# ScalarE's table sets loaded by hand in a two-layer fp32 decoder trunk

## The diff under test

Twelve table loads are written by hand. As the program runs through two layers they are: one of the exp-and-ln set at the start, and one more in layer 1; per layer one of the silu set after the last exponential of the attention, one of the exp-and-tanh set ahead of `decays(0)`, one of the silu set ahead of the z gates, one of the exp-and-tanh set ahead of the cross attention's queries; one of the silu set ahead of the dense FFN, and one ahead of the first expert pair. No table load is placed automatically any more. The two one-element Silu activations on `silu_one`, one ahead of the first expert pair and one at the head of the loop over the other pairs, are gone, with their tile. Nothing else is changed.

```diff
@@ -30,6 +30,8 @@
 I32 = mybir.dt.int32
 ACT = mybir.ActivationFunctionType
 AX = mybir.AxisListType
+
+SET_EXP_LN, SET_SILU, SET_EXP_TANH = "natural_log_exp_and_others", "silu_and_others", "exp_and_others"
 
 P = 128
 D = 1024
@@ -218,7 +220,6 @@
         mask2 = sb("mask2", [P, NT, 2 * NE + 2])
         comb2 = sb("comb2", [P, NT, 2 * NE + 1])
         wslot = sb("wslot", [P, 1])
-        silu_one = sb("silu_one", [P, 1])
         visits = sb("visits", [P, 4])
         visits_i = sb("visits_i", [P, 1], I32)
 
@@ -555,6 +556,7 @@
                 act.activation(up0_hi[:, :], raw_at(first + 1), ACT.Copy).then_inc(hi_made, 1)
                 made[0] = first + 2
 
+            act.preload_act_table_set(SET_EXP_LN)
             act.wait_ge(consts, 10)
             act.activation(tri_gt_r[:, :], tri_gt[:, :], ACT.Copy).then_inc(tri_r, 1)
             for l in range(DEPTH):
@@ -587,6 +589,8 @@
                         act.activation(va[:, t, :], ps[:, OUT_NO[l, "v", 0, t] % 2, :], ACT.Copy).then_inc(out_read_act, 1)
                         feed(UNIT_OF[l, "q", 0] + t + 1)
                 feed(UNIT_OF[l, "q", 0] + 2)
+                if l:
+                    act.preload_act_table_set(SET_EXP_LN)
                 if l == 0:
                     act.wait_ge(params_in, 48)
                     act.activation(wr_hi, wr_k, ACT.Copy).then_inc(wr_hi_made, 1)
@@ -668,6 +672,7 @@
                 pad(3)
                 y_out(1)
                 exp_att(3)
+                act.preload_act_table_set(SET_SILU)
                 pad(4)
                 silu(0)
                 y_out(2)
@@ -704,6 +709,7 @@
                     act.activation(xtok[:, r // 2, (r % 2) * 512:(r % 2) * 512 + 512], ps[:, 2 + r, :],
                                    ACT.Copy).then_inc(x_tok, 1)
                 gate("ga", 2)
+                act.preload_act_table_set(SET_EXP_TANH)
                 decays(0)
                 gate("ga", 3)
                 act.wait_ge(st_ps, l + 1)
@@ -897,7 +906,7 @@
                     split_e(3)
                     act.wait_ge(r_mask, 1)
                     act.activation(rt1[:, 4, :], rt1[:, 3, :], ACT.Exp).then_inc(r_exp, 1)
-                    act.activation(silu_one[:, :], one[:, 0:1], ACT.Silu)
+                    act.preload_act_table_set(SET_SILU)
                     act.wait_ge(g0_ps, 1)
                     act.activation(act0[:, 0, :], ps[:, 0, 0:256], ACT.Silu).then_inc(g0_silu, 1)
                     act.wait_ge(unit_used, MOE0 + 2)
```

## The computation

```python
u = rmsnorm(h, norm_mix[i])
z, xbc, dt_raw, qkv, g_ssd, g_sb = split(u @ w_in[i])
xbc = silu(causal_dwconv(xbc))                       # silu
dt = softplus(dt_raw + dt_bias)                      # exp, ln
a = dt * -exp(a_log)                                 # exp
# stick-breaking attention, two blocks of 128 queries, 8 heads of 64
zb = einsum('bhtd,bhsd->bhts', q, k) * scale
log_keep = where(mask, log_sigmoid(-zb), 0.0)        # exp, ln
log_between = cumsum(log_keep, reverse=True) - log_keep
att = where(mask, exp(log_sigmoid(zb) + log_between), 0.0)   # exp
y_sb = att @ v
# SSD
decay = exp(a_cum[t] - a_cum[s])                     # exp
y_ssd = rmsnorm((y_diag + y_off + x * d_skip) * silu(z))     # silu
merged = sigmoid(g_ssd) * (y_ssd @ w_ssd_o) + sigmoid(g_sb) * (y_sb @ w_sb_o)   # tanh
h = h + merged @ w_out[i]
p = softmax(q_x @ k_x)                               # exp
h = h + (p @ v_x) @ wo
h = h + swiglu(...) or moe_ffn(...)                  # silu, and one exp for the router's weights
```

## Baseline

| | before |
|---|---|
| time, median of 3 (lowest to highest) | 1587.09 us (1585.77 to 1587.41) |
| the profiled execution's own time, its span | 1587.21 us, 1585.5 us |
| PE busy | 1555.0 us (98%) |
| VectorE busy | 1204.2 us (76%) |
| ScalarE busy | 1003.0 us (63%) |
| granted clock of TensorE, mean | 0.998 |
| weight units loaded from HBM | 264 + 115 of 1 MB |
| table loads on ScalarE | 32, each 1283 ns |
| of these in one layer | L606 1, L617 1, L627 2, L628 4, L634 2, L654 1, L690 1, L722 1, L758 1 |
| the other four | L559, L593, L808, L900 |

### One profiled run, no edit

One profiled execution on the slowest core, in us unless ns is written; L12 is line 12 of the kernel. 1 busy time (PEld: TensorE's weight loads), 2 busy tenths in 40 slices (PEclk: granted clock), 3 DMA queues, 4 the chain that ended last, 5 costly groups with the idle time before them and its releaser, 6 DMA issues.

```text
span 1585.5 us, 24104 instructions
## 1 busy us (share of the span) xinstructions
PE 1555.0 (98%) x9052; PEld 1358.9 (86%) x9052; DVE 1204.2 (76%) x1079; ACT 1003.0 (63%) x996; POOL 82.5 (5%) x82
## 2 busy tenths in 40 slices
PE   8999999999999999999999999999999999999998
PEld 7899999899998999999788888888878888788886
DVE  5596675554455597675788998989979899898996
ACT  5773545544444774645577776777767777677775
POOL 3012100000000112100000000000000000000000
PEclk9999999999999999999999999999999999999999
DMA  7334554454554234555479998999978999799993
GB/s 271 132 120 175 185 186 158 163 200 173 197 186 162 91 134 160 188 198 200 159 289 372 358 367 328 349 374 348 375 300 345 375 351 371 305 338 382 350 363 140
DMA packets 57247, 405.07 MB, mean 255 GB/s; under 512 B 6848, under 2 KB 6976, under 8 KB 8656
## 3 DMA queue, kind: packets, MB, share of 16 engines
q1 hardware_dynamic: 56016, 399.77, 67.1%
q0 software_dynamic: 1152, 4.26, 0.8%
HBM read 402.96 MB, written 1.05 MB: 255 GB/s over the span
## 4 chain that ended last, share of the span: by engine, by line
PE 91%; ACT 3%; DVE 3%; issue 1%; POOL 0%; DVEq 0%; ACTq 0%; POOLq 0%
PE ps L1581 28%; PE ps L1583 28%; PE ps L1582 28%; PE ps L2135 1%; PE ps L1852 1%; PE ps L1648 1%; DVE wlo L973 1%; ACT whi L880 0%; ACT whi L500 0%; DVE wlo L1482 0%; PE ps L1664 0%; PE ps L1768 0%; PE ps L2087 0%; PE ps L2088 0%; PE ps L1914 0%
## 5 line engine op out<-in xcount | busy, mean ns | idle before, releaser
L1482 DVE TENSOR_TENSOR wlo<-raw_e,whi 128x2048 fp32r<-128x2048 f32 x261 | 597.6, 2292 | 72.6 <-ACT whi L880 66.9
L880 ACT ACTIVATE whi<-raw_e 128x2048 fp32r<-128x2048 f32 x261 | 499.8, 1916 | 56.0 <-PE ps L1583 43.2
L973 DVE TENSOR_TENSOR wlo<-raw,whi 128x2048 fp32r<-128x2048 f32 x113 | 269.3, 2387 | 121.1 <-ACT whi L500 120.9
L500 ACT ACTIVATE whi<-raw 128x2048 fp32r<-128x2048 f32 x113 | 216.4, 1916 | 105.3 <-PE ps L1583 104.4
L1581 PE MATMUL ps<-whi,xn_r 128*128 128x512 f32 x696 | 278.9, 401 | 0.6 <-issue 0.6
L1583 PE MATMUL ps<-wlo,xn_r 128*128 128x512 f32 x696 | 272.4, 391 | 0.0
L1582 PE MATMUL ps<-whi,o_both 128*128 128x512 f32 x696 | 271.2, 390 | 0.0
L1581 PE MATMUL ps<-u_hi,whi 128*128 128x256 f32 x912 | 260.5, 286 | 0.5 <-DVE wlo L973 0.5
L1582 PE MATMUL ps<-u_hi,wlo 128*128 128x256 f32 x912 | 257.9, 283 | 0.0
L1583 PE MATMUL ps<-u_lo,whi 128*128 128x256 f32 x912 | 257.9, 283 | 0.0
L1581 PEld LDWEIGHTS ps<-u_hi,whi 128*128 128x128 f32 x912 | 174.7, 192 | 6.2 <-issue 3.5
(11 more groups left out here) (341 smaller groups left out, 2054.9 us busy)
## 6 DMA issues: line engine op xcount, KB each, us to landing
raw_e<-units SPq DMA_DIRECT2D x264, 1024.0 KB, 4.9
raw<-units SPq DMA_DIRECT2D x115, 1024.0 KB, 4.8
xtok<-mem POOLq DMA_DIRECT2D x2, 1024.0 KB, 5.5
xc<-gain_rows POOLq DMA_DIRECT2D x4, 512.0 KB, 6.7
h<-x SPq DMA_DIRECT2D x2, 512.0 KB, 3.9
out<-xn SPq DMA_DIRECT2D x1, 512.0 KB, 2.7
out<-xn SPq DMA_DIRECT2D x2, 256.0 KB, 2.6
wdt<-w_dt SPq DMA_DIRECT2D x1, 64.0 KB, 3.8
```

What stands on the lines that cost most here:

```text
L500: act.activation(whi[:, u % HL, :], raw_at(u), ACT.Copy).then_inc(hi_made, 1)
L880: act.activation(whi[:, (MOE0 + j) % HL, :], raw_e[:, (RAW + j) % RAW_E, :], ACT.Copy).then_inc(hi_made, 1)
L973: dve.tensor_tensor(out=wlo[:, u % HL, :], in0=raw_at(u), in1=whi[:, u % HL, :].bitcast(F32), op=ALU.subtract).then_inc(lo_made, 1)
L1482: dve.tensor_tensor(out=wlo[:, (MOE0 + j) % HL, :], in0=raw_e[:, (RAW + j) % RAW_E, :], in1=whi[:, (MOE0 + j) % HL, :].bitcast(F32), op=AL ...
```

## A guess before measuring

TensorE, busy 98% of the span, was taken as the bound. Gains of 1.7 (attention), 0.4 (cross attention) and 0.3 us (loop's Silu) summed to 2.4 us, 0.15%, giving 1584.7 us, range 1582.4 to 1587.0.

## On the chip

Faster: a run takes 0.55% less time than it did.

The changed kernel takes 1577.65 us (median of 5, 1577.51 to 1578.19); the kernel before, beside it, 1586.04 us. The ratio is 0.9945, interval 0.9934 to 0.9957: faster by about half a per cent, 8.4 us between the medians. The profiled execution took 1578.19 us, its span is 1576.5 us.

The account below looks back on a forecast made before the run.

Parts of the forecast that it names:

- the 0.3 us forecast for that Silu: Head of the loop over expert pairs: the one-element Silu, 0.2 us three times, was counted as 0.3 us of gain.
- stands behind an idle time that waits for instructions and not for a table: Loop's head: said of the idle time before the one-element Silu, for which 0.3 us of gain was counted.
- a way to make them longer: Loop's head: changed instruction stream might lengthen 10.4 us of instruction waits by more than the gain; then about 1588.5 us.
- 2.1 us of waits that end in softplus and exp: Attention: TensorE waits of 1.3 us (L1768) and 0.8 us (L1786); 1.7 us of the 2.1 counted as gain.
- the whole room: Attention: TensorE's idle 0.5 us in layer 0 and 2.0 us in layer 1 were called the room there is.
- 0.4 us forecast for its exp load: Cross attention: exp load moves ahead of the query results into idle time, may shorten L1926's 1.1 us waits by 0.4 us.
- The count: ScalarE: 20 of 32 table loads of 1.283 us go, ten per layer, shedding 25.7 us in all.

## Review

### Why the prediction was wrong

**The main cause lay where almost nothing was forecast.** Two thirds of the gain, 6.0 of 9.0 us of span, came from the loop over expert pairs: the waits of about 5 us on ScalarE behind the branch back to its head are gone. The kernel before with 80 instructions added ahead of that loop, and every table load kept, took 1580.9 us instead of 1586.9 us; the changed kernel with 24 added took 1581.7 us instead of about 1577.5 us, and the waits were back (4.9 and 4.8 us on ScalarE). With the one-element Silu put back at the loop's head it took 1577.48 us, so nothing is seen of the 0.3 us forecast for that Silu. It is the place of the loop in ScalarE's instruction stream that counts, and the change moved it by 21 instructions by taking out 20 loads and a Silu. Of the 6.0 us the two waits themselves took 3.8 us of TensorE's time by the records, and a fall of the granted clock behind the first about 1.7 us (an estimate: 4 us at a mean of 0.57).

**The step that failed: "stands behind an idle time that waits for instructions and not for a table".** This was said of the one-element Silu at the loop's head. The sentence was right and the conclusion from it wrong. The 10.4 us of waits for instructions were read as fixed: no gain was forecast from them, and a change of the stream was named only as a way to make them longer. But these waits depend on where the loop lies, and an edit ahead of it moved them in either direction. The trace of the kernel before told as much: 10.4 us over three rounds is not 3.5 us each. At the first and the third round it shows

```profile
975.94 0.20 ACT L949 ACTIVATE silu_one<-one 128x1 f32<-128x1 f32 x1 [0.52 <-issue]
...
1374.81 0.20 ACT L949 ACTIVATE silu_one<-one 128x1 f32<-128x1 f32 x1 [5.03 <-issue]
```

and 4.88 us at the second. So only the branch back cost it, and not the straight way into the loop.

How the place decides it is in part argued. Count ScalarE's instructions from the kernel's first. The loop waits at places 872 to 1183 (the kernel before) and 875 to 1184 (the changed one with 24 added). It does not wait at 851 to 1160 (the changed kernel), 851 to 1162 (with the Silu put back) and 952 to 1263 (the kernel before with 80 added). More is not worse and less not better, so borders must matter. The waiting kernel before fetches five packets more in each of rounds 2 and 3. The Trainium skill, page Runtime: NRT & Kernel Launch, section Instruction fetch mechanics, says that the sequencer prefetches straight on and holds two pages, and that a taken branch to a page outside them stalls on the fetch; the waits and packets here agree. By that page's 512 instructions in 32 KiB, an 8 KB packet holds 128 (an estimate); a loop of 310 then covers three or four such blocks, and the runs fit if four is one too many, with a border between places 1163 and 1183. The same section gives blocks of 16 KiB, 256 instructions; with two of them held, the five places fit as well, with the same border. The packets speak for the smaller block: q14, which the waits follow, moves 8 KB each, and five a round is four blocks and the next one, where blocks of 16 KB in packets of 8 KB would make an even number. Neither the border nor the size was measured by itself.

**The attention: the mechanism was right, the size too small.** The forecast was 1.7 us, from 2.1 us of waits that end in softplus and exp. The loads measured 3.4 us by the time and 3.1 us by the trace, between the kernel before with 80 instructions added and the changed one with the Silu put back. The idle time was read as the whole room, but a matmul's record is longer than the spacing to the next one (0.28 against 0.12 us here), so it hides part of a wait. Ahead of the first head pair's product with the values, in layer 0, the trace of before shows

```profile
64.75 0.28 PE L1583 MATMUL ps<-u_lo,whi 128*128 128x256 f32 x1
65.41 0.66 PE L1786 MATMUL ps<-sbw,zs 128*64 128x256 f32 x4 [0.38 <-DVE sbw L1111]
```

and that of after

```profile
64.98 0.28 PE L1591 MATMUL ps<-u_lo,whi 128*128 128x256 f32 x1
65.19 0.66 PE L1794 MATMUL ps<-sbw,zs 128*64 128x256 f32 x4
```

From start to start this is 0.66 us before and 0.21 us after: 0.45 us gained, and only 0.38 us written as idle. Ahead of the same pair's sums of the softplus (L1768 before, L1776 after) it is 0.39 and 0.12 us in layer 0, 0.27 us gained and no idle time written at all. In layer 1 the same two places gave 1.54 - 0.12 = 1.42 us and again 0.45 us. Together these are 2.6 us of the 3.1, where the records write 2.0 us of idle time; the other 0.5 us were not located.

**The cross attention gave nothing (0.4 us forecast for its exp load, moved ahead of the query results).** TensorE's wait there is 1.1 us before and after. The load ran while ScalarE would have waited for VectorE's maximum: with the load ahead of it the exp started at 270.47 us, without it at 269.91 us, on a kernel that was 0.44 us ahead by then and 0.44 us ahead at the next results: nothing was left of it.

**The count was right:** 20 loads fewer, ScalarE's busy time down from 1003.0 to 976.0 us. Of those 27 us, about 3 reached the end.

### What to carry to other kernels

Before crediting a change with what it computes, look whether it moved the code of a loop: compare the packets on the instruction queues and the waits called "issue" at each loop's head. If a long loop waits there in every round but the first, the cure may be a few instructions more or fewer ahead of it, and this can be tried with one line. One loop at five places was measured here, so how often it helps is not shown. And measure what a wait costs TensorE from start to start of its matmuls, not by the idle time between their records.

### What the runs showed of the hardware

A branch back to a loop's head cost ScalarE 4.8 to 5.0 us. The same branch cost nothing to speak of when the loop lay 21 places earlier (the changed kernel) or 80 later (0.5 us over three rounds). A wait of 1.8 us on TensorE behind it was followed in one trace, and one of 1.9 us in another trace was not, by a stretch at the lower level of the granted clock (mean 0.57 from 1178 to 1182 us). The round took 3.4 us more there (kernel before against the changed one) and 1.8 us more where the clock stayed (the changed kernel with 24 instructions added). A table load took 1.283 us each time, with no gap behind it: the activation started 10 to 20 ns after its end. The Trainium skill, page ScalarE: Activation LUTs, section What ACT_TABLE_LOAD costs, has the same 1283 ns and about 1380 ns of drain beside it; in this chain no such drain shows, as 50.26 + 1.28 us is followed by the exp at 51.55 us.
